# Token groups of 512, 264 and 256 columns in place of three of 344 in a decoder layer

## The edit

The three groups become 512, 264 and 256 tokens wide, with starts 0, 512 and 776, everywhere where a group is multiplied, normed, evacuated or split. The number of instructions stays; the prompt part of the last group is 248 tokens wide. The first four output blocks of 128 tokens now belong to the first group alone. The gate buffers SIL and GF are sized for 512, and RSTD takes their room.

```diff
-TG = T // NG
-PG = TG - NS
+SIZES = (512, 264, 256)
+STARTS = (0, 512, 776, T)
+PG = SIZES[-1] - NS
...
+        SILOFF = off
         for i in range(2):
-            SIL.append(arena.at(f"SIL{i}", [P, TG], F32, off)); off += up32(4 * TG)
+            SIL.append(arena.at(f"SIL{i}", [P, max(SIZES)], F32, off)); off += 4 * max(SIZES)
...
-            NT.append(arena.at(f"NT{i}", [P, KT, TG], F32, o)); o += 4 * KT * TG
+            NT.append(arena.at(f"NT{i}", [P, KT, SIZES[i]], F32, o)); o += 4 * KT * SIZES[i]
+        TWOOFF = o
         RSTD = []
-        for g in range(NG):
-            RSTD.append(arena.at(f"RSTD{g}", [P, TG], F32, o)); o += up32(4 * TG)
+        for g, o in enumerate((SILOFF, SILOFF + 12 * max(SIZES), SILOFF + 4 * max(SIZES))):
+            RSTD.append(arena.at(f"RSTD{g}", [P, SIZES[g]], F32, o))
...
         def group(g):
-            return slice(g * TG, (g + 1) * TG)
+            return slice(STARTS[g], STARTS[g + 1])
...
-                    last = mm3(pe, bk[:, 0:TG], Whi[s][:, k, :], Wlo[s][:, k, :],
+                    last = mm3(pe, bk[:, 0:SIZES[g]], Whi[s][:, k, :], Wlo[s][:, k, :],
                                Hhi[:, k, group(g)], Hlo[:, k, group(g)], k == 0, k == KT - 1)
...
-        def silu_act(act, x, u, i):
+        def silu_act(act, x, u, i, g):
+            n = SIZES[g]
             act.wait_ge(x.up_done, u + 7)
             act.wait_ge(x.gf_done, u + 1)
-            act.activation(SIL[i % 2][:, :], bank[2 * (i % 2)][:, 0:TG], ACT.Silu).then_inc(x.silu_done, 1)
+            act.activation(SIL[i % 2][:, 0:n], bank[2 * (i % 2)][:, 0:n], ACT.Silu).then_inc(x.silu_done, 1)
...
-            n = TG if g < NG - 1 else PG
-            cols = slice(g * TG, g * TG + n)
+            n = SIZES[g] if g < NG - 1 else PG
+            cols = slice(STARTS[g], STARTS[g] + n)
...
-                pe.wait_ge(ln_hi, ln[3].k_at((b * P + P - 1) // TG, KT - 1))
+                pe.wait_ge(ln_hi, ln[3].k_at(0 if b < 4 else 1, KT - 1))
```

More of the change, by code:

```diff
@@ L164, in build @@
         SIL, GF = [], []
+        SILOFF = off
         for i in range(2):
-            SIL.append(arena.at(f"SIL{i}", [P, TG], F32, off)); off += up32(4 * TG)
+            SIL.append(arena.at(f"SIL{i}", [P, max(SIZES)], F32, off)); off += 4 * max(SIZES)
         for i in range(2):
-            GF.append(arena.at(f"GF{i}", [P, TG], F32, off)); off += up32(4 * TG)
+            GF.append(arena.at(f"GF{i}", [P, max(SIZES)], F32, off)); off += 4 * max(SIZES)
         Ghi, Glo = [], []
@@ L366, in down_pe @@
             for j in range(2):
-                last = mm3(pe, bk[:, 0:TG], Whi[4 + j][:, d, :], Wlo[4 + j][:, d, :],
+                last = mm3(pe, bk[:, 0:SIZES[g]], Whi[4 + j][:, d, :], Wlo[4 + j][:, d, :],
                            Ghi[j][:, group(g)], Glo[j][:, group(g)], j == 0, j == 1)
@@ L405, in g_hi_act @@
             act.wait_ge(x.gf_done, u + 3)
-            act.activation(Ghi[j][:, group(g)], GF[i % 2][:, :], ACT.Copy).then_inc(x.g_hi, 1)
+            act.activation(Ghi[j][:, group(g)], GF[i % 2][:, 0:SIZES[g]], ACT.Copy).then_inc(x.g_hi, 1)
         def refill_after(units, i):
@@ L419, in ffn_act @@
                     continue
-                silu_act(act, x, ub + i, i)
+                silu_act(act, x, ub + i, i, g)
                 g_hi_act(act, x, ub + i, i, j, g, db - before + KT * (g + 1))
@@ L431, in ffn_act, with gf_dve @@
                     norm_y_act(act, norm, i - 2)
-        def gf_dve(dve, x, u, i):
+        def gf_dve(dve, x, u, i, g):
+            n = SIZES[g]
             dve.wait_ge(x.silu_done, u + 1)
             dve.wait_ge(x.g_ready, u + 1)
-            dve.tensor_tensor(GF[i % 2][:, :], SIL[i % 2][:, :], bank[2 * (i % 2) + 1][:, 0:TG],
+            dve.tensor_tensor(GF[i % 2][:, 0:n], SIL[i % 2][:, 0:n], bank[2 * (i % 2) + 1][:, 0:n],
                               ALU.mult).then_inc(x.gf_done, 1)
         def down_dve(dve, x, v, d, g, bk):
-            n = TG if g < NG - 1 else PG
-            cols = slice(g * TG, g * TG + n)
+            n = SIZES[g] if g < NG - 1 else PG
+            cols = slice(STARTS[g], STARTS[g] + n)
             dve.wait_ge(x.down_done, v + UNIT_D + 1)
@@ L445, in down_dve @@
             if g == NG - 1:
-                last = dve.tensor_tensor(yS[:, d, :], yS[:, d, :], bk[:, PG:TG], ALU.add)
+                last = dve.tensor_tensor(yS[:, d, :], yS[:, d, :], bk[:, PG:SIZES[g]], ALU.add)
             last.then_inc(x.y_evac, 1)
@@ L451, in ffn_dve @@
             for i in range(done, len(units)):
-                gf_dve(dve, x, ub + i, i)
+                gf_dve(dve, x, ub + i, i, units[i][1])
                 if before is not None and not before.norm and i <= NG:
@@ L476, in g_lo_pool @@
             pool.wait_ge(x.g_hi, u + 1)
-            pool.tensor_tensor(Glo[j][:, group(g)], GF[i % 2][:, :], Ghi[j][:, group(g)].bitcast(F32),
+            pool.tensor_tensor(Glo[j][:, group(g)], GF[i % 2][:, 0:SIZES[g]], Ghi[j][:, group(g)].bitcast(F32),
                                ALU.subtract).then_inc(x.g_ready, 1)
@@ L603, in prep_gate @@
                 dve.wait_ge(mod_prep, prep_steps[0])
-        TWO = [arena.at(f"TWO{g}", [P, 2, TG], F32, LNOFF + 26176 + 8 * TG * g) for g in range(NG)]
+        TWO = [arena.at(f"TWO{g}", [P, 2, SIZES[g]], F32, TWOOFF + 8 * STARTS[g]) for g in range(NG)]
         two_added, sum_done = sem("two_added"), sem("sum_done")
@@ L612, in two_sums @@
                 return
-            n = TG if g < NG - 1 else PG
-            own = slice(g * TG, g * TG + n)
+            n = SIZES[g] if g < NG - 1 else PG
+            own = slice(STARTS[g], STARTS[g] + n)
             two = TWO[g][:, :, 0:n]
@@ L648, in mean_pe @@
             pe.wait_ge(sum_done, n.n_at(g))
-            sum_pe(pe, bank[MEAN_BANK[n.i][g]][:, 0:TG], lambda k: TWO[g][:, k, :], 2).then_inc(ln_mean, 1)
+            sum_pe(pe, bank[MEAN_BANK[n.i][g]][:, 0:SIZES[g]], lambda k: TWO[g][:, k, :], 2).then_inc(ln_mean, 1)
         def var_pe(pe, n, g):
             pe.wait_ge(ln_squared, n.n_at(g))
-            sum_pe(pe, bank[VAR_BANK[n.i][g]][:, 0:TG], lambda k: SQ[:, k, group(g)]).then_inc(ln_var, 1)
+            sum_pe(pe, bank[VAR_BANK[n.i][g]][:, 0:SIZES[g]], lambda k: SQ[:, k, group(g)]).then_inc(ln_var, 1)
         def center(dve, n, g):
@@ L657, in center @@
             dve.wait_ge(ln_mean, n.n_at(g))
-            mean = bank[MEAN_BANK[n.i][g]][:, 0:TG].unsqueeze(1).to_broadcast([P, KT, TG])
+            mean = bank[MEAN_BANK[n.i][g]][:, 0:SIZES[g]].unsqueeze(1).to_broadcast([P, KT, SIZES[g]])
             dve.tensor_tensor(y, y, mean, ALU.subtract).then_inc(ln_centered, 1)
@@ L678, in scaled @@
                 y = Y[:, 4 * half:4 * half + 4, group(g)]
-                dve.tensor_tensor(y, y, RSTD[g][:, :].unsqueeze(1).to_broadcast([P, KT // 2, TG]),
+                dve.tensor_tensor(y, y, RSTD[g][:, :].unsqueeze(1).to_broadcast([P, KT // 2, SIZES[g]]),
                                   ALU.mult).then_inc(ln_scaled, 1)
         def input_dve(dve, n, g):
-            cols = PG if g == NG - 1 else TG
-            own = slice(g * TG, g * TG + cols)
+            cols = PG if g == NG - 1 else SIZES[g]
+            own = slice(STARTS[g], STARTS[g] + cols)
             if n.norm:
@@ L688, in input_dve @@
             if g == NG - 1:
-                ts = NT[g % 2][:, :, PG:]
+                ts = NT[g % 2][:, :, PG:SIZES[g]]
                 step_dve(dve, dve.tensor_tensor(ts, Y[:, :, TP:], A9[:, :, 1:], ALU.mult))
@@ L698, in input_dve @@
                     dve.wait_ge(ln_samp_hi, n.i + 1)
-                    dve.tensor_tensor(Hlo[:, :, TP:], NT[g % 2][:, :, PG:], Hhi[:, :, TP:].bitcast(F32), ALU.subtract)
+                    dve.tensor_tensor(Hlo[:, :, TP:], NT[g % 2][:, :, PG:SIZES[g]], Hhi[:, :, TP:].bitcast(F32), ALU.subtract)
                 if k:
@@ L725, in std @@
             act.wait_ge(ln_var, n.n_at(g))
-            act.activation(RSTD[g][:, :], bank[VAR_BANK[n.i][g]][:, 0:TG], ACT.Sqrt, bias=epst[:, 0:1]).then_inc(ln_std, 1)
+            act.activation(RSTD[g][:, :], bank[VAR_BANK[n.i][g]][:, 0:SIZES[g]], ACT.Sqrt, bias=epst[:, 0:1]).then_inc(ln_std, 1)
         def load_sqrt(act):
@@ L732, in input_hi @@
         def input_hi(act, n, g):
-            cols = PG if g == NG - 1 and n.mod else TG
-            own = slice(g * TG, g * TG + cols)
+            cols = PG if g == NG - 1 and n.mod else SIZES[g]
+            own = slice(STARTS[g], STARTS[g] + cols)
             for k in range(KT):
@@ L750, in input_hi @@
                     act.wait_ge(ln_samp, n.i + 1)
-                    act.activation(Hhi[:, :, TP:], NT[g % 2][:, :, PG:], ACT.Copy).then_inc(ln_samp_hi, 1)
+                    act.activation(Hhi[:, :, TP:], NT[g % 2][:, :, PG:SIZES[g]], ACT.Copy).then_inc(ln_samp_hi, 1)
         win = io["w_in"][0].rearrange("(k p) n -> p k n", p=P)
@@ L770, in tile_pe @@
                         pe.wait_ge(fresh, KT * g + k + 1)
```

(28 more changed lines are left out.)

## The program it belongs to

```python
def layer_norm(x, g, b):
    mu = jnp.mean(x, -1, keepdims=True)
    var = jnp.mean(jnp.square(x - mu), -1, keepdims=True)
    return (x - mu) * lax.rsqrt(var + 1e-5) * g + b

def swiglu(h, wg, wu, wd):            # wg, wu: 1024 x 2816, wd: 2816 x 1024
    return (jax.nn.silu(h @ wg) * (h @ wu)) @ wd

# trunk, one layer; mod holds 9 vectors made from the condition c
h = x * (1 + mod[:, 1]) + mod[:, 0]
x = layer_norm(ALPHA * x + 0.5 * mod[:, 2] * swiglu(h, ffn1_wg, ffn1_wu, ffn1_wd), ...)
h = x * (1 + mod[:, 4]) + mod[:, 3]
out, k_a, v_a, k_b, v_b = mixer(h)    # h @ w_in, attention, @ w_out
x = layer_norm(ALPHA * x + mod[:, 5] * out, ...)
h = x * (1 + mod[:, 7]) + mod[:, 6]
x = layer_norm(ALPHA * x + 0.5 * mod[:, 8] * swiglu(h, ffn2_wg, ffn2_wu, ffn2_wd), ...)
```

## Baseline

| | |
|---|---|
| time, median of 3 | 2271.35 us (2271.01 to 2274.94) |
| span of the profiled execution (its own time is not given apart from it) | 2265.1 us |
| TensorE matmul busy | 2161.6 us, 95% |
| TensorE weight load busy | 1976.8 us, 87% |
| VectorE, ScalarE, GpSimd busy | 34%, 26%, 27% |
| split products of 344 columns (lines 211 to 213) | 3 x 2736 + 3 x 1056 matmuls |
| chain that ended last | lines 211, 212, 213: 26%, 25%, 25% |

### Profiler output for the unedited kernel

How to read it: one execution, slowest core, us unless ns; L and a number is a source line. 1 busy time by engine, 2 the same in 40 slices (tenths; PEclk the granted TensorE clock), 3 DMA queues, 4 the chain that set the end, 5 groups by cost and what they waited for, 6 DMA issues and landing times.

```text
span 2265.1 us, 33136 instructions
## 1 busy us (share of the span) xinstructions
PE 2161.6 (95%) x13244; PEld 1976.8 (87%) x13244; DVE 778.9 (34%) x1709; ACT 580.7 (26%) x1071; POOL 614.4 (27%) x397
## 2 busy tenths in 40 slices
PE   6799999999999998999979989999999999999997
PEld 2689999999999997998844449899999999999995
DVE  1532122321223229202365652751222211222327
ACT  2311111112111123422265561361111111111114
POOL 1232322223222230124233333132323232323210
PEclk8899999999999999999989999999999999999999
DMA  8372222321321110413242012111111111111002
GB/s 288 131 231 94 84 66 93 112 93 38 112 93 38 47 38 19 148 47 108 101 169 106 1 38 66 38 47 48 56 37 56 37 56 37 56 37 56 28 1 75
DMA packets 168942, 171.36 MB, mean 76 GB/s; under 512 B 14370, under 2 KB 130834, under 8 KB 168324
## 3 DMA queue, kind: packets, MB, share of 16 engines
q1 hardware_dynamic: 168836, 169.84, 23.2%
HBM read 156.91 MB, written 19.20 MB: 78 GB/s over the span
## 4 chain that ended last, share of the span: by engine, by line
PE 87%; DVE 6%; ACT 2%; issue 2%; SPq 2%; DMA 1%; POOL 0%; DVEq 0%; ACTq 0%
PE psum L211 26%; PE psum L213 25%; PE psum L212 25%; PE psum L1086 2%; PE psum L546 2%; PE psum L1145 1%; PE psum L987 1%; DVE NT L694 1%; PE psum L1443 1%; DMA ADA<-in_w_ada 1%; SPq L499 1%; PE psum L644 1%; DVE Y L659 1%; DVE Y L679 1%; PE psum L1136 1%
## 5 line engine op out<-in xcount | busy, mean ns | idle before, releaser
L211 PE MATMUL psum<-Hhi,Whi 128*128 128x344 f32 x2736 | 878.7, 321 | 19.5 <-DVE Hlo L703 10.3
L213 PE MATMUL psum<-Hhi,Wlo 128*128 128x344 f32 x2736 | 875.2, 320 | 0.0
L212 PE MATMUL psum<-Hlo,Whi 128*128 128x344 f32 x2736 | 874.4, 320 | 0.0
L313 POOL TENSOR_TENSOR Wlo<-RAW,Whi 128x1024 fp32r<-128x1024 f32 x158 | 383.2, 2446 | 696.9 <-ACT Whi L309 696.3
L211 PEld LDWEIGHTS psum<-Hhi,Whi 128*128 128x128 f32 x2736 | 515.9, 189 | 29.9 <-issue 23.0
L213 PEld LDWEIGHTS psum<-Hhi,Wlo 128*128 128x128 f32 x2736 | 515.6, 188 | 0.0
L212 PEld LDWEIGHTS psum<-Hlo,Whi 128*128 128x128 f32 x2736 | 514.9, 188 | 0.3
L436 DVE TENSOR_TENSOR GF<-SIL,psum 128x344 f32<-128x344 f32 x132 | 67.6, 512 | 902.7 <-ACT SIL L400 900.1
L443 DVE SCALAR_TENSOR_TENSOR Y<-psum,G,Y 128x344 f32<-128x344 f32 (+1 forms) x528 | 301.2, 573 | 180.5 <-PE psum L213 180.5
L211 PE MATMUL psum<-Ghi,Whi 128*128 128x344 f32 x1056 | 340.2, 322 | 2.4 <-DVE Y L443 2.4
L212 PE MATMUL psum<-Glo,Whi 128*128 128x344 f32 x1056 | 338.0, 320 | 0.0
(11 more groups left out here) (192 smaller groups left out, 1312.0 us busy)
## 6 DMA issues: line engine op xcount, KB each, us to landing
ADA<-in_w_ada SPq DMA_DIRECT2D x38, 1024.0 KB, 9.6
RAW<-in_ffn_wg SPq DMA_DIRECT2D x44, 512.0 KB, 3.8
RAW<-in_ffn_wu SPq DMA_DIRECT2D x44, 512.0 KB, 3.7
RAW<-in_ffn_wd SPq DMA_DIRECT2D x44, 512.0 KB, 3.7
RAW<-in_w_in SPq DMA_DIRECT2D x36, 256.0 KB, 3.2
SK<-in_cache_a_k SPq DMA_DIRECT2D x24, 256.0 KB, 3.5
SK<-in_cache_a_v SPq DMA_DIRECT2D x24, 256.0 KB, 3.7
joint_rows<-joint_heads SPq DMA_DIRECT2D x1, 4608.0 KB, 27.7
```

Source lines behind the costliest of these rows:

```text
L211: pe.matmul(out, whi, xhi, start=first, stop=False)
L212: pe.matmul(out, whi, xlo, start=False, stop=False)
L213: return pe.matmul(out, wlo, xhi, start=False, stop=last)
L313: pool.tensor_tensor(Wlo[slot][:, :, :], RAW[raw][:, :, :], Whi[slot][:, :, :].bitcast(F32), ALU.subtract).then_inc(W[phase].ready, 1)
```

## Forecast, written ahead of the run

It took TensorE to bound the kernel wherever the change acts. Products unchanged, more idle at two norms (2 us each) and the start (0.6), about -2 us at the end: +2 to +3 us, so 2273 us, range 2259 to 2298.

## Measured

The kernel now needs 0.71% more time.

The kernel took **2289.11 us** (median of 3, 2288.44 to 2289.60) where the kernel before took 2271.35: 1.0071 times as long, 95% interval 1.0051 to 1.0091, so slower by 12 to 21 us. The profiled execution after had a span of 2286.7 us at a time of 2288.44.

What follows compares the result with a forecast made beforehand.

Steps and rivals of the forecast that it cites:

- equal time the likeliest case: Whole kernel: within 0.2% of the kernel before, chance 0.40, against faster 0.26 and slower 0.34.
- the sign of the sum: Whole kernel: all terms together make it slower, by +2 to +3 us.
- Products: no gain and no loss: FFN matmul stream: periods become about 227, 123 and 120 ns, mean again 157 ns, so its time stays equal.
- the 13 ns above the columns: FFN matmuls: 157 ns each against 143 ns of columns; the excess was supposed a fixed cost of a weight change.
- The weight load sets the pace, 2495 us: FFN matmuls: short groups stay at 157 ns, the long one takes 216, about 2495 us; no chance of its own given.
- 0.6 us more idle TensorE at the start: Start of the kernel: TensorE idles 0.6 us more, on top of existing waits for the split input.
- 2 us more idle TensorE at each of two norms: Two norms: last group's products cover less of the first group's longer centering, leaving TensorE idle 2 us more at each.
- Centering covered less by the last products: Norms: the last group's products hide less of the first group's growing centering; the reason for 2 us at each of two.
- Paid back at the end, -2 us: Kernel end: longer first group (+3.6 us) is repaid by four output blocks needing only it and a shorter rest.
- the 6.9 forecast: Last norm: the first group's scaled output grows from 4.64 to 6.9 us.

## Afterwards

### Why the kernel got slower, and where the prediction was right or wrong

The main cause: group 0 is the group on which TensorE restarts after a norm, and with 512 columns its serial chain takes longer and begins later. After norm 1 the first product comes 4.7 us later: 1.8 us because groups 0 and 1 keep the last products busy longer before centering may begin, 2.9 us because VectorE's reciprocal, scaling and first split input run over 512 columns and not 344. After norm 2 it comes 11.5 us later, since there centering, ScalarE's squares and TensorE's variance sum of group 0 lie bare too (1.5 us later start, 2.5 for centering and squares, 4.6 for the variance sum, 2.9 for the rest). With VectorE's reciprocal of group 0 alone left out (3.35 us in each of three norms) the kernel fell from 2289.1 to 2278.6 us (2271.1 to 2281.9 in ten runs). A second cause, less surely measured, is TensorE's clock, which falls in the longer waits: with idle matmuls in those waits the kernel took 2284.5 us, and the intervals overlap.

The prediction had forecast 2273 us (2259 to 2298), with equal time the likeliest case. The range held, and the sign of the sum; the sum itself, +2 to +3 us, was far too small for the 17.8 measured. That 2289 lies in the range is owed to its width, and not to a term that leads there.

- *Products: no gain and no loss.* Right, and shown: with the new widths in the 18 middle FFN chunks alone the kernel took 2275.2 us where the one before took 2271.2, and one stretch of more than nine chunks of FFN 2 differs by 1.24 us in 656. Its form was wrong: I took the 13 ns above the columns as fixed and expected 227, 123 and 120 ns. Measured were 231, 121 and 117: the excess grows with the width (about 4 ns and 0.445 ns a column fit all four widths), and the sum is the same.
- *The weight load sets the pace, 2495 us.* Wrong as a rival: loads follow each other at 117 ns where they must, though the record of each lasts 190.
- *0.6 us more idle TensorE at the start.* Not seen: with the first group 512 wide the first down product came after 124 to 125 us in six traces, with 344 after 127.6 and 126.2 in two.
- *2 us more idle TensorE at each of two norms.* This is the step that failed: right mechanism, mis-sized term. Measured were 4.7 us at norm 1 and 11.5 at norm 2 with w_out, of which the first chunk of FFN 2 gives back 4.2. I had counted what centering is no longer covered by, but not that reciprocal, scaling and split input of group 0 stand in line behind it (2.9 us at each norm; VectorE works through both halves of the scaling before the first low part), nor that at norm 2 squares and variance sum lie bare (1.1 and 4.6 us), nor the clock.
- *Left out: the clock.* In the changed kernel TensorE waited 6.0 us after norm 1, and its granted clock was then at 1.2 GHz for twelve products, 0.43 us each for 0.23, 2.3 us lost; it fell again at projection tile 4 (the first tile behind the four that are taken in group by group) and twice around norm 2, where it made the variance sum of group 0 10.05 us long and not 7.13. Before, the wait after norm 1 was 2.4 us and the clock stayed at 2.4 GHz there. With idle matmuls put into those waits the clock stayed up; the time came to 2284.5 us, 4.7 us less by medians (intervals overlap) and 7 us less in the traces. The Trainium skill, TensorE: Matmul & The Clock Gate, section "What's actually happening", says that "the default state is throttled, and activity releases the throttle"; the traces agree, with 0.50 granted right after the wait and 1.00 where idle matmuls ran in it.
- *Left out: ScalarE's order after norm 1.* Group 0's four projection tiles hold TensorE for 4 x 24 x 232 ns = 22 us, where it was 15. ScalarE, which works in order, begins the three residual scalings only behind them (927.67 us; 5.75, 4.10 and 4.05 us long) and gets to the weight split of tile 4 at 941.78, when TensorE is ready for it: 4.1 us from product to product, and the clock falls. The wait itself adds nothing, since a pause among the first tiles has shrunk by as much (7.58 to 3.50 us): with the clock kept up the projection took 229.2 us, as before the change, and 233.2 without. Doing the split first moved the wait to tile 6, since SyncE's next weight loads stand behind the store of the residual: 2294.6 us.
- *Centering covered less by the last products.* Right, and 1.8 us was nearly the whole of my 2 us at norm 1. VectorE's centering of group 0 (4.42 us) also stalls the down products for 2.0 us, as their three PSUM banks run full; at norm 1 this costs nothing in itself, as VectorE's chain ends later anyway.
- *Paid back at the end, -2 us.* Wrong: from the last chunk's down products to the end it is +4.5 us. The last group's steps did shrink (variance sum 4.64 to 3.47 us), and the first group's scaled output grew to 5.75 us and not to the 6.9 forecast, but centering of group 0 already starts 2.7 us later there (19.45 against 16.74 us into the stage), and the clock fell in the last down products.

Not settled: how much each term is worth alone. With the new widths everywhere but in the middle chunks the kernel took 2294.7 us, 5.6 more than with the whole change, and its trace has more half-speed stretches in projection and attention. An estimate can take the clock out. In 21 runs of the kernel before, the span goes from 2263.4 us at a mean granted clock of 0.988 to 2275.9 at 0.981, and a line through them falls by 1.4 us for each 0.001. Put on one clock with this slope, which reaches beyond the clocks of those 21 runs, the changed kernel (0.979) lies about 11 us above the one before, the one without the reciprocal of group 0 about 4, the one with the new widths everywhere but in the middle chunks (0.975) about 11, no more than the whole change, and the one with them in the middle chunks alone about 4, so that the two parts still sum to some 4 us too much. By this estimate some 7 of the 18 us come with the clock, and so do the 5.6 us. Where it falls is not decided by the length of one wait: with groups of 344 TensorE waited 2.4 us after norm 1 both in the kernel before, where 1.00 was granted behind it, and with the new widths in the middle chunks alone, where it was 0.71.

### What to carry to other kernels

Where a stream of matmuls is cut into groups, its own time may not care how the cut is made, but the group that comes first behind a serial stage does: its width is the length of the chain on which TensorE restarts. Cost each step of that chain by its columns, from the last product ahead of it to the first behind it, at each place anew, since steps that are covered in one norm can lie bare in another, and ask of every wait that it lengthens whether TensorE's clock will still be up at its end. An engine that works in order carries the delay on: look also at what stands behind the moved work in its queue, weight splits and loads above all.

### What the runs showed of the hardware

- A float32r matmul against 128x128 weights, each loaded anew, came every 117, 121, 157 and 231 ns for 256, 264, 344 and 512 columns. The Trainium skill, TensorE: Matmul & The Clock Gate, section "Back-to-back issue gap", gives N / 2.4 + 2.5 ns for an isolated warm matmul; an estimate from it is 109, 113, 146 and 216 ns. The measured distances are longer, by 8 to 15 ns and the more the wider the matmul; for these operands the measurement decides.
- A weight load whose record lasts 190 ns follows the last one after 117 ns without holding up the matmuls.
